# Two attention gate values moved to VectorE, a gate's value put between two scans, constants and a weight split moved in the first slots of a hybrid decoder kernel

### Which function is being tuned?

```python
def _mixer_a(u, h0, conv_prev, w_in, cw, cb, wr, br, wi, bi, lam, w_out):
    xg = u @ w_in
    xb, gate = xg[..., :D_RNN], xg[..., D_RNN:]
    xc, conv_new = _causal_conv(xb, conv_prev, cw, cb)          # y = b; y += xp[:, k:k + T] * w[k], k = 0..3
    h, h_last = _rg_lru(xc, h0, wr, br, wi, bi, lam)
    y = (h.astype(u.dtype) * jax.nn.silu(gate)) @ w_out
    return y, h_last, conv_new

def _rg_lru(xc, h0, wr, br, wi, bi, lam):
    xf = xc.astype(jnp.float32)
    r = jax.nn.sigmoid(_block_diag(xf, wr.astype(jnp.float32), br.astype(jnp.float32)))
    i = jax.nn.sigmoid(_block_diag(xf, wi.astype(jnp.float32), bi.astype(jnp.float32)))
    log_a = -LRU_C * r * jax.nn.softplus(-lam.astype(jnp.float32))
    a = jnp.exp(log_a)
    b = jnp.sqrt(-jnp.expm1(2.0 * log_a)) * (i * xf)
    b = b.at[:, 0].add(a[:, 0] * h0.astype(jnp.float32))
    _, h = lax.associative_scan(combine, (a, b), axis=1)        # h[t] = a[t] * h[t - 1] + b[t]
    return h, h[:, -1]

def _mixer_b(u, kbuf, vbuf, w_in, sinks, w_out):
    proj = u @ w_in                                             # q, k, v, gate
    ...
    o = o.reshape(Bn, T, Q_W).astype(u.dtype)                   # windowed attention with sinks
    return (o * jax.nn.silu(gate)) @ w_out, new_k, new_v

def _trunk(x, p, lru_h, conv_st, kc, vc, weights):
    ...
    for i in range(DEPTH):                                      # layer 0: mixer_a, layer 1: mixer_b
        u = _rmsnorm(h, norm_g[i])
        ...
        h = h + y
        gate = jax.nn.sigmoid((_rmsnorm(h, ple_norm_g[i]) @ w_ple_gate[i]).astype(jnp.float32)).astype(h.dtype)
        h = h + gate * (p[i] @ w_ple_proj[i])
    return (_rmsnorm(h, final_norm_g), ...)
```

### What was edited?

Four things are done. (1) In the attention, the values and low parts of the last two gate tiles (t = 6, 7) are made on VectorE in its last step, with semaphores of their own (late_val, late_lo); the tanh of tile 7 comes in step 7, behind the copy of the last attention tiles and ahead of the high part of tile 5; the high part of the last weight block split in the attention comes behind the loop. (2) In slots 42 to 47, silu and value of gate m - 1 come ahead of the scan of tile 32 + m, instead of behind it. (3) At the start VectorE makes the decay constants before the low parts of x, and not behind them. (4) The low part of weight block 3 is made on VectorE ahead of the first tile's taps instead of behind them. The warm-up of TensorE is 30 products instead of 22.

```diff
@@ -165,7 +165,7 @@
 GATE_BANKS = {5: 1, 6: 2}
 BANK_BUSY, BANK_SPREAD = 5, (4, 6)
 SPLITS_WAIT = O0 - 4
-WARM_UP = 22
+WARM_UP = 30
 BANK, BEFORE = [], []
 _held, _turn = {}, 0
 for _p in range(BASE + NPROD):
@@ -257,6 +257,7 @@
 
 
 LAST_STEP = value_step(KT - 1)
+LATE = KT - 2
 for _j in range(3, KT):
     assert value_step(_j - 3) <= _j - GATES_BEFORE + TANH_LAG
 
@@ -493,6 +494,7 @@
         b_done, lru_done = stage("b_done"), stage("lru_done")
         tanh_done, silu_done = stage("tanh_done"), stage("silu_done")
         y_val = {"y1": stage("y1_val")}
+        late_val, late_lo = stage("late_val"), stage("late_lo")
         h_new = {o: stage("h_" + o) for o in ("in1", "fin")}
         p_in, p_hi, p_lo = stage("p_in", 16), stage("p_hi_done"), stage("p_lo_done")
         v_turned, v_ready, v_step = stage("v_turned"), stage("v_ready"), stage("v_step")
@@ -660,9 +662,11 @@
                         for u in (2 * STEPS[i], 2 * STEPS[i] + 1):
                             keep_old(u)
                     for t in tiles_in(i):
-                        y_value(t)
+                        if t < LATE:
+                            y_value(t)
                     for t in tiles_in(i):
-                        y_low("y1", t)
+                        if t < LATE:
+                            y_low("y1", t)
                     if i < len(STEPS) and STEPS[i] != "samples":
                         for u in (2 * STEPS[i] + 4, 2 * STEPS[i] + 5):
                             if u < UNITS:
@@ -860,8 +864,10 @@
                 w = FLAT if o == "y0" else TO
                 if o == "y0":
                     act.wait_ge(proj_free.sem, proj_free.at(BASE + KT + t + 1))
+                elif t < LATE:
+                    act.wait_ge(y_val[o].sem, y_val[o].at(t + 1))
                 else:
-                    act.wait_ge(y_val[o].sem, y_val[o].at(t + 1))
+                    act.wait_ge(late_val.sem, late_val.at(t - LATE + 1))
                 nc.scalar.activation(BHI[:, t, 0:w] if o == "y0" else a_hi(t, w), TG[:, t % 3, 0:w],
                                      ACT.Copy).then_inc(hi[o].sem, 1)
 
@@ -908,15 +914,18 @@
                         unit_exps(2 * after)
                         unit_exps(2 * after + 1)
                     t = i - TANH_LAG + GATES_BEFORE
-                    if 0 <= t < KT:
+                    if 0 <= t < KT - 1:
                         gate_tanh(G1 + t, 2 * KT + t, "y1")
                     if i == n + 2:
                         o_tiles(STEPS[-1])
+                        gate_tanh(G1 + KT - 1, 3 * KT - 1, "y1")
                     for t in tiles_in(i):
                         y_high("y1", t)
-                    if i < KT:
+                    if i < KT - 1:
                         for j in highs_in(G1 + i):
                             split_high(j)
+                for j in highs_in(G1 + KT - 1):
+                    split_high(j)
 
 
             act.wait_ge(dve_setup.sem, 2)
@@ -1164,6 +1173,19 @@
                 tg = TG[:, i % KT % 3, 0:w]
                 v.scalar_tensor_tensor(tg, tg, 1.0, GH[:, i % 2, 0:w], ALU.add, ALU.mult).then_inc(silu_done.sem, 1)
 
+            def late_value(t):
+
+                tg = TG[:, t % 3, 0:TO]
+                dve.wait_ge(silu_done.sem, silu_done.at(KT + t + 1))
+                dve.wait_ge(o_read.sem, o_read.at(t // 2 + 1))
+                dve.wait_ge(os_read.sem, 1)
+                v.tensor_tensor(tg, tg, OT[:, t, :], ALU.mult).then_inc(late_val.sem, 1)
+
+            def late_low(t):
+                h, l = a_hi(t, TO), a_lo(t, TO)
+                dve.wait_ge(hi["y1"].sem, hi["y1"].at(t + 1))
+                v.tensor_tensor(l, TG[:, t % 3, 0:TO], h.bitcast(F32), ALU.subtract).then_inc(late_lo.sem, 1)
+
             def embed(c, i, m, o):
 
                 s, w, h = m % 2, tokens(BASE + c), resid(m, o)
@@ -1224,17 +1246,19 @@
                     j = i - 1 + GATES_BEFORE
                     if i < len(STEPS) + 2 and i >= 2:
                         silu(KT + i - 2, TO)
-                    if i == len(STEPS) + 2:
-                        silu(2 * KT - 2, TO)
-                        for w in lows_in(G1 + i):
+                    if i == len(STEPS) + 3:
+                        late_value(KT - 2)
+                        silu(2 * KT - 1, TO)
+                        late_value(KT - 1)
+                        late_low(KT - 2)
+                        late_low(KT - 1)
+                        for w in lows_in(G1 + i - 1):
                             split_low(w)
-                    if i == len(STEPS) + 3:
-                        silu(2 * KT - 1, TO)
                     if 0 <= j < KT:
                         if i >= 2:
                             dve.wait_ge(silu_done.sem, silu_done.at(KT + i - 1))
                         half_gate(G1 + j, inv_rms(N_IN1)[:, HALO:TB])
-                    if i == len(STEPS) + 1:
+                    if i in (len(STEPS) + 1, len(STEPS) + 2):
                         silu(KT + i - 1, TO)
                     after = STEPS[i + 1] if i + 1 < n else None
                     if after == "samples":
@@ -1273,11 +1297,6 @@
             z, z2, q = SP[:, 2, :], SP[:, 3, :], SP[:, 4, :]
             setup(v.tensor_tensor(z2, z, z, ALU.mult))
             setup(v.tensor_scalar(q, z2, 1.0 / 17, None, ALU.mult))
-            for k in range(KT):
-                x_low(0, k)
-                if k == 0:
-                    split_low(0)
-            split_low(1)
             for d in (15, 13, 11, 9, 7, 5, 3):
                 setup(v.scalar_tensor_tensor(q, q, 1.0 / d, z2, ALU.add, ALU.mult))
             setup(v.scalar_tensor_tensor(q, q, 1.0, z, ALU.add, ALU.mult))
@@ -1285,6 +1304,11 @@
             setup(v.scalar_tensor_tensor(q, q, 2.0, SP[:, 5, :], ALU.mult, ALU.add))
             setup(v.tensor_scalar(C1[:, 0, :], q, -4.0, None, ALU.mult))
             setup(v.tensor_scalar(C1[:, 1, :], q, 2.0, None, ALU.mult))
+            for k in range(KT):
+                x_low(0, k)
+                if k == 0:
+                    split_low(0)
+            split_low(1)
             dve.wait_ge(memset_done.sem, MEMSETS)
 
             for s in range(SLOTS):
@@ -1315,15 +1339,21 @@
                         inverse(0)
                     if s < WAKE:
                         conv_input(s)
+                    if s == 0:
+                        split_low(3)
                     if g > LAST:
                         scale_gate(m)
                     if 0 <= t < TILES:
                         damp_input(t)
                     if t == TILES - 1:
                         sample_states(KT - LAG, KT)
+                    early = g > LAST and BASE + m in ripe
                     for u in ripe:
+                        if early and u == BASE + m:
+                            silu_first(m - 1)
+                            y_value(m - 1)
                         scan(u)
-                    if g > LAST:
+                    if g > LAST and not early:
                         silu_first(m - 1)
                         y_value(m - 1)
                     ahead = X_TILES.get(m, ()) if g < LAST else ()
@@ -1333,7 +1363,7 @@
                     if s < WAKE:
                         for k in range(1 + len(ahead), TAPS):
                             tap(s, k)
-                if s == 0 or RING - 5 <= s < RING - 3:
+                if RING - 5 <= s < RING - 3:
                     split_low(s + 3)
                 if g >= LAST and s - BASE < SPLITS_WAIT:
                     for j in lows_in(s - BASE):
@@ -1497,6 +1527,9 @@
             def in_order(o):
                 return lambda k: (lo[o], k + 1)
 
+            def y_ready(k):
+                return (lo["y1"], k + 1) if k < LATE else (late_lo, k - LATE + 1)
+
             def mean_square(o, n, count):
 
                 w = norm_width(n)
@@ -1674,7 +1707,7 @@
                             low_passes(p + i, half)
                             project(p + i, None, half)
                     elif m == 0:
-                        together(p, RING_BANKS, in_order("y1"), KT // 2)
+                        together(p, RING_BANKS, y_ready, KT // 2)
                     elif m >= RING_BANKS:
                         project(p)
                 elif kind in "Pp":
```

### What does the profiler show before the change?

The page is one execution under the profiler, slowest core; times in us unless marked ns, Lnnn a source line. Parts: engine busy times, 40 slices in busy tenths (PEclk is TensorE's granted clock), DMA queues, the critical chain, the costliest instruction groups (busy, mean ns, idle before and its releaser), DMA issues.

```text
span 538.3 us, 8615 instructions; the slowest of 8 cores (528.2 to 538.3 us)
## 1 busy us (share of the span) xinstructions
PE 511.2 (95%) x3083; PEld 488.0 (91%) x3083; DVE 426.6 (79%) x662; ACT 373.6 (69%) x670; POOL 263.0 (49%) x221
## 2 busy tenths in 40 slices
PE   7789999999999999999998999999999998979996
PEld 6378988999999999999988999999999986879995
DVE  3288999989999999999779877596466888757653
ACT  4367899899988988978987455475345656657542
POOL 0056536644773575359857523433034434856441
PEclk9898999999999999999998999999999999989999
DMA  2498553221233100223232274434346422317102
GB/s 104 160 296 117 46 33 32 50 40 42 31 31 32 30 0 2 79 80 118 78 119 78 79 226 163 135 106 132 109 146 191 162 79 80 118 44 250 60 21 79
DMA packets 21713, 50.83 MB, mean 94 GB/s; under 512 B 4136, under 2 KB 11048, under 8 KB 21544
## 3 DMA queue, kind: packets, MB, share of 16 engines
q1 hardware_dynamic: 21672, 50.30, 34.7%
HBM read 48.67 MB, written 1.62 MB: 93 GB/s over the span
## 4 chain that ended last, share of the span: by engine, by line
PE 34%; DVE 33%; ACT 16%; issue 8%; POOL 3%; DMA 3%; SPq 2%; ACTq 0%; POOLq 0%; DVEq 0%
PE psum L1490 30%; DVE conv_out L1096 9%; DVE root_then_scan L1128 5%; DVE operand_a L1062 3%; DMA w_raw<-w_big 3%; DVE psum L1107 3%; DVE w_split L1073 2%; DVE psum L1079 2%; ACT root_then_scan L840 2%; SPq L532 2%; ACT decay L821 2%; ACT conv_out L803 1%; ACT L811 1%; DVE inv_rms L1067 1%; POOL operand_a L641 1%
## 5 line engine op out<-in xcount | busy, mean ns | idle before, releaser
L1490 PE MATMUL psum<-operand_a,w_split 128*128 128x420 f32 (+4 forms) x1392 | 265.7, 345 | 14.6 <-DVE w_split L1073 5.6
L1490 PEld LDWEIGHTS psum<-operand_a,w_split 128*128 128x128 f32 x1392 | 247.7, 192 | 24.3 <-DVE w_split L1073 9.2
L1490 PE MATMUL psum<-operand_b_hi,w_split 128*128 128x260 f32 (+2 forms) x560 | 119.8, 303 | 0.1
L611 POOL TENSOR_TENSOR square_sum<-square_sum,square 128x420 f32<-128x420 f32 (+3 forms) x55 | 63.1, 1148 | 88.8 <-ACT square L771 87.6
L1490 PEld LDWEIGHTS psum<-operand_b_hi,w_split 128*128 128x128 f32 x560 | 92.7, 188 | 1.9 <-issue 1.4
L1490 PE MATMUL psum<-operand_b_lo,w_split 128*128 128x260 f32 (+2 forms) x280 | 84.0, 300 | 0.0
L1096 DVE SCALAR_TENSOR_TENSOR conv_out<-psum,vec,conv_out 128x416 f32<-128x416 f32 (+1 forms) x120 | 76.3, 636 | 8.6 <-ACT conv_out L803 6.9
L1073 DVE TENSOR_TENSOR w_split<-w_raw,w_split 128x1024 fp32r<-128x1024 f32 x55 | 75.4, 1377 | 4.7 <-ACT w_split L757 4.7
L627 POOL TENSOR_TENSOR conv_lo<-conv_out,conv_hi 128x416 fp32r<-128x416 f32 (+1 forms) x40 | 43.6, 1089 | 64.4 <-ACT conv_hi L763 64.2
L757 ACT ACTIVATE w_split<-w_raw 128x1024 fp32r<-128x1024 f32 x68 | 71.0, 1047 | 4.6 <-DMA w_raw<-w_big 4.6
L620 POOL TENSOR_TENSOR input_then_h<-input_then_h,root_then_scan 128x416 f32<-128x416 f32 (+1 forms) x40 | 52.5, 1323 | 16.5 <-ACT root_then_scan L840 16.5
(11 more groups left out here) (174 smaller groups left out, 777.1 us busy)
## 6 DMA issues: line engine op xcount, KB each, us to landing
w_raw<-w_big SPq DMA_DIRECT2D x68, 512.0 KB, 3.3
x_then_resid<-x SPq DMA_DIRECT2D x24, 210.0 KB, 5.9
w_pairs_raw<-w_pairs SPq DMA_DIRECT2D x8, 256.0 KB, 3.6
x_then_resid<-x SPq DMA_DIRECT2D x8, 208.0 KB, 12.2
x_then_resid<-x SPq DMA_DIRECT2D x8, 194.0 KB, 4.6
y_out<-y SPq DMA_DIRECT2D x4, 260.0 KB
w_ri_raw<-w_ri SPq DMA_DIRECT2D x1, 1024.0 KB, 13.2
p_raw<-p SPq DMA_DIRECT2D x1, 388.0 KB, 6.6
```

The costliest lines, as they stand in the source:

```text
L611: nc.gpsimd.tensor_tensor(ACC[:, 0:w], ACC[:, 0:w], SQ[:, k % 2, 0:w], ALU.add).then_inc(added[o].sem, 1)
L1490: ins = nc.tensor.matmul(bank(p), w_part(j, part)[:, row + k, :], x, start=(k == 0 and n == 0), stop=(k == nk - 1 and n == 2))
```

### What were the times without the change?

| what | value |
|---|---|
| time, median of 3 runs | 537.74 us (534.95 to 573.93) |
| the profiled execution: its own time | 540.13 us |
| span of the slowest core in it (all cores: 528.2 to 538.3 us) | 538.3 us |
| PE busy | 511.2 us (95%) |
| DVE busy | 426.6 us (79%) |
| ACT busy | 373.6 us (69%) |
| POOL busy | 263.0 us (49%) |
| chain that ended last | PE 34%, DVE 33%, ACT 16%, issue 8%, POOL 3%, DMA 3% |

### What happened to the run time?

The edit saved 0.59% of the run time.

The kernel after takes 534.52 us (median), the kernel before 537.86 us: the ratio is 0.9941, with a 95% interval of 0.9922 to 0.9959. The change wins about 3.3 us.

What follows compares the result with a forecast made beforehand. The prediction took TensorE, 95% busy, to bound nearly the whole run, and summed 537.7 - 4 - 3 + 1.5 = 532 us, range 527 to 536.5. Chances: faster by over 2% 0.17, within 2% 0.80, slower 0.03.

Steps and rivals of the forecast that it cites:

- The end of the attention: Output product after the attention: last low part at about 473.5 instead of 478.32, gain bounded by TensorE's idle time, minus 4 us.
- The feared hold of VectorE's late values behind GpSimd: Attention tail: late values held behind GpSimd, tail wins nothing; with later slots delayed 1.5 to 2 us, 539.5 us.
- The gate tiles: Gate 1's value about 1.5 us sooner, part of the 72 products' slowness and a 0.6 us wait go; minus 3 us.
- The start: Block 3's split held to about 39.7, taps done at 43.0, TensorE starting at 43.0 and not 41.46; plus 1.5 us.
- The forecast that without a hold the time would be about 527 us: Start: split not held, TensorE starts at 39.4, its 2.48 us wait and slow products go; about 527 us.
- Constants and warm-up: Start of the kernel: earlier decay constants and longer TensorE warm-up lie off the path; 0 us.
- The sum of the three terms: Whole kernel: minus 4 at the attention's end, minus 3 in the gate tiles, plus 1.5 at the start, giving 532 us.

### Why was the prediction right in sign and range, and where its steps missed?

The kernel went from 537.86 to 534.52 us, a ratio of 0.9941 (0.9922 to 0.9959). The main cause is the end of the attention: with the values and low parts of the last two gate tiles on VectorE, TensorE's two waits there, 4.4 us, are gone, and with the old placement put back the kernel took 539.84 us, 5.3 us more. The start took back about half of it: with the weight split put back behind the convolution taps, the kernel took 531.77 us, 2.75 us less.

**The end of the attention, predicted at minus 4 us: right mechanism, sized too small.** The prediction had VectorE finish the last low part soon behind GpSimd's row, and took the win as bounded by TensorE's idle time in one slice of the page. VectorE did so: its last low part came 1.2 us behind GpSimd's last. The feared hold of VectorE's late values behind GpSimd stayed small: they took 0.85 and 0.90 us, against 0.43 us for the low part of the same size with GpSimd idle. TensorE's idle time was 2.26 us behind the bank of gate 7 and 2.10 us behind the low part of tile 7, 4.4 us in sum on each core; both went to nothing. With the first products behind the waits, slower by 0.3 us in sum, that is 4.7 us: from the last values of the attention to the end of the kernel it took 71.9 us with the old placement put back, and 67.2 us with the new one. What the prediction left out here is the clock. In the kernel before the products behind the second wait ran at a lower clock on four of the eight cores: on the slowest core 18 of them took 3.95 us, 219 ns each, against 123 ns in the same work after, at a mean granted clock of 0.70. That is 1.5 us more on those cores (73.4 to 73.8 us to the end, against 71.9 to 72.2 us on the others). By the times the part is worth 5.3 us; the 0.6 us beyond the 4.7 us are in no trace of the run with the old placement, where no core lost time to the clock.

**The gate tiles, predicted at minus 3 us: won as foreseen, then given back.** Putting the gate's value between the two scans cut TensorE's wait for gate 1 from 2.01 to 0.34 us, the 72 products behind it from 14.64 to 13.10 us where the clock had fallen, and the stretch from the last gate product of the recurrence to the output product from 30.6 to 27.6 us. The step that failed is that this was counted as won for good. The output product needs the low parts of gates 5 to 7 from GpSimd, and these were done 34.1 us behind the last gate product of the recurrence before (32.7 us on the two cores whose clock had not fallen) and 33.8 us after, where GpSimd took 4.96 us for three of them beside VectorE's splits of weights. TensorE came 3 us sooner to a work that was ready at most 0.3 us sooner, and the next stretch, to the last values of the attention, grew from 161.2 to 163.0 us. With the scan put first again it is 161.2 us on all cores. Net, by these stretches, the part wins 1.2 us on cores whose clock had fallen behind the wait, and loses 0.2 us on the others; the times, 535.67 us without it and 534.52 us with it, do not settle what it is worth, as their intervals against the kernel before overlap (0.9909 to 0.9958 and 0.9922 to 0.9959).

**The start, predicted at plus 1.5 us: right mechanism, sized too small.** The low part of weight block 3 was foreseen to be held until GpSimd's long subtraction ends, with the taps behind it. It was: it stood 4.75 us and ended 1.1 us behind GpSimd, and TensorE's fourth projection, which needs the bank that the taps free, began 3.2 us behind GpSimd's end on all eight cores, where it had been 1.5 us (median). This difference is the predicted 1.5 us, within 0.2 us. But the stretch from the second projection to the last gate product of the recurrence grew by 3.0 us, from 243.2 to 246.2 us. What the sum left out is the clock: TensorE's wait ahead of the projection grew from 2.48 to 5.22 us on the slowest cores, and in the 6 us from its start the mean granted clock was 0.50 to 0.59 on six cores and 0.72 on two, where it had been 0.72 to 0.76 on five and had not fallen on the two that waited under 0.9 us. From the projection's start to the first gate product it took 4.3 us, and 3.6 us before. The rest is not separated; GpSimd's subtraction also ended 0.7 us later behind the second projection (10.9 and 10.2 us). With the split put back behind the taps the stretch to the last gate product fell to 243.0 us. With the block's high part made ahead of GpSimd's subtraction, the same split in the same place took 1.22 us and the kernel 531.00 us, so that the hold, and not the place, is the cause. The forecast that without a hold the time would be about 527 us missed by 4 us: of the 6 us won up to the first gate product, about 2 us were lost again before the last one.

The Trainium skill, page "SBUF — State Buffer", section "SBUF: two separate sides", says that a VectorE instruction with two SBUF inputs and a GpSimd one that reads SBUF exclude each other for a whole instruction, by which one starts first. The traces agree for the order in which GpSimd was first: the split stood 4.75 us, against 1.22 us with no GpSimd work beside it, while the three taps, each with one input in PSUM, ran in 2.02 us beside GpSimd.

**Constants and warm-up, predicted at 0.** No run took them alone. With everything of the start changed but the split's move, TensorE's fourth projection began 1.1 us behind GpSimd's end, against 1.5 us before; so the earlier constants may be worth some tenths of a microsecond.

The sum of the three terms, minus 5.5 us, was off by 2 us. That it was no more is partly luck, as the misses partly cancel: 1.3 us more won at the end, 1.8 us less in the gate tiles, 1.3 us more lost at the start.

### What carries over to other kernels?

Before moving an instruction ahead of a critical one, look at what the other engine does in the new place: a VectorE subtraction of two SBUF tiles put inside a 4.6 us GpSimd operation costs the rest of that operation, and moving its producer ahead of that operation (here one ScalarE copy) brought the kernel from 534.52 to 531.00 us. Leaving the subtraction behind the critical work brought it to 531.77 us, which the times can't tell apart from that. When a change lets the bounding engine come sooner to its next stage, check when the inputs of that stage are ready, and count only the smaller of the two gains. A wait of TensorE of some 2 us costs more than itself where the products behind it run at the lower clock, but not where a second wait follows that another engine ends: with the old placement put back, slow products only shortened that wait, from 2.1 to 0.6 us.

### What did the runs show of the hardware?

The same 2.0 us wait of TensorE, at the same place of the same program, was followed by slow products on some cores (72 in 14.64 us) and by fast ones on others (13.09 us): on six of eight cores in the kernel before, and on four of eight with the scan put first again. Two waits of 2.26 and 2.10 us, 4 us apart, were followed by the lower clock behind the second on four of eight cores in the kernel before; with the old placement put back into the changed kernel, the clock fell behind the first on five of eight cores, and there the second wait was 0.6 us. The first loads of a core decide its start by up to 8 us: the second projection began between 21.2 and 29.6 us in one execution of the kernel before, so that spans of two single executions can't be compared without counting from a common point.
